# A two-block transformer forward pass: GpSimd's multiplications of a modulation chunk wait for each other one by one

## The edit

The four multiplications of a half were issued one behind the other, each counted, with one wait behind the fourth. Now each is waited for before the next is issued.

```diff
                 for k in range(k0, k0 + KT // 2):
-                    ch.mark(G.tensor_tensor(ada_late[:, k:k + 1, :], ada_late[:, k:k + 1, :],
-                                            along(c_silu[:, k:k + 1], CH), ALU.mult))
-                ch.wait()
+                    ch(G.tensor_tensor(ada_late[:, k:k + 1, :], ada_late[:, k:k + 1, :],
+                                       along(c_silu[:, k:k + 1], CH), ALU.mult))
```

## The program it belongs to

```python
mod = jax.nn.silu(c) @ ada_w + ada_b          # (1024) @ (1024, 6144), per layer
sh_m, sc_m, gt_m, sh_f, sc_f, gt_f = jnp.split(mod[:, None, :], 6, axis=-1)
h = rms_norm(x, norm_mix) * (1 + sc_m) + sh_m
...
x = x + gt_m * (jnp.concatenate([o_a, o_b, o_c], axis=-1) @ w_out)
h = rms_norm(x, norm_ffn) * (1 + sc_f) + sh_f
gate, up = jnp.split(h @ w_gate_up, 2, axis=-1)
return x + gt_f * ((jax.nn.silu(gate) * up) @ w_down)
```

## Where the time went without the edit

| what | value |
|---|---|
| time, median of 3 runs | 1512.59 us (1510.53 to 1513.15) |
| profiled execution, its own time | 1512.65 us |
| its span | 1510.8 us |
| TensorE matmuls busy | 1451.1 us (96%) |
| VectorE busy | 1015.4 us (67%) |
| ScalarE busy | 790.8 us (52%) |
| GpSimd busy | 309.1 us (20%) |
| GpSimd multiplications at L2862 | 64, 87.9 us busy |
| GpSimd additions at L2869 | 48, 106.2 us busy |

### Profiler output for the unedited kernel

One profiled execution on the slowest core, in us unless ns is written; L12 is line 12 of the kernel. 1 busy time (PEld: TensorE's weight loads), 2 busy tenths in 40 slices (PEclk: granted clock), 3 DMA queues, 4 the chain that ended last, 5 costly groups with the idle time before them and its releaser, 6 DMA issues.

```text
span 1510.8 us, 28634 instructions
## 1 busy us (share of the span) xinstructions
PE 1451.1 (96%) x11986; PEld 1340.0 (89%) x11986; DVE 1015.4 (67%) x1380; ACT 790.8 (52%) x1332; POOL 309.1 (20%) x194
## 2 busy tenths in 40 slices
PE   7998999999999989999999998999999999999997
PEld 3996689999889867999998997889998998999986
DVE  1786547977667855577556787568876646588754
ACT  3774555443357545454444554466554456565642
POOL 0002313999910132068000001100000001000000
PEclk9999989999999999999999998999999999999999
DMA  9555865665654554365444732264444534345442
GB/s 385 190 198 224 292 212 217 257 229 199 247 180 172 206 228 182 112 251 196 150 169 171 272 140 84 112 223 169 170 161 181 223 135 162 112 175 198 151 176 82
DMA packets 31934, 286.73 MB, mean 190 GB/s; under 512 B 3079, under 2 KB 11559, under 8 KB 12488
## 3 DMA queue, kind: packets, MB, share of 16 engines
q1 hardware_dynamic: 27400, 266.11, 47.2%
q0 software_dynamic: 2304, 16.78, 3.0%
q10 hardware_dynamic: 2112, 2.15, 0.5%
HBM read 283.92 MB, written 7.39 MB: 193 GB/s over the span
## 4 chain that ended last, share of the span: by engine, by line
PE 76%; DVE 9%; ACT 8%; issue 3%; DMA 2%; POOL 1%; SPq 0%; POOLq 0%; DVEq 0%; ACTq 0%
PE bank L687 16%; PE bank L689 16%; PE bank L688 16%; PE bank L1179 10%; PE bank L1180 5%; PE bank L1124 2%; ACT w_hi L1559 2%; PE bank L853 1%; DVE w_lo L2121 1%; PE bank L812 1%; PE bank L826 1%; DMA ring<-ada 1%; PE bank L841 1%; PE bank L866 1%; DVE h L2079 1%
## 5 line engine op out<-in xcount | busy, mean ns | idle before, releaser
L687 PE MATMUL bank<-hi_T,w_hi 128*128 128x256 f32 x2040 | 584.5, 286 | 7.9 <-DVE mix_lo L2148 4.0
L2121 DVE TENSOR_TENSOR w_lo<-ring,w_hi 128x2048 fp32r<-128x2048 f32 (+3 forms) x215 | 481.4, 2248 | 162.7 <-ACT w_hi L1559 160.6
L689 PE MATMUL bank<-hi_T,w_lo 128*128 128x256 f32 x2040 | 578.8, 284 | 0.0
L688 PE MATMUL bank<-h_lo,w_hi 128*128 128x256 f32 x1912 | 541.3, 283 | 0.0
L1559 ACT ACTIVATE w_hi<-ring 128x2048 fp32r<-128x2048 f32 (+3 forms) x215 | 370.5, 1725 | 243.7 <-PE bank L689 109.9
L687 PEld LDWEIGHTS bank<-hi_T,w_hi 128*128 128x128 f32 x2040 | 392.3, 192 | 14.0 <-DVE mix_lo L2148 4.5
L689 PEld LDWEIGHTS bank<-hi_T,w_lo 128*128 128x128 f32 x2040 | 392.5, 192 | 0.0
L688 PEld LDWEIGHTS bank<-h_lo,w_hi 128*128 128x128 f32 x1912 | 366.7, 192 | 0.6 <-issue 0.2
L1179 PE MATMUL bank<-act_both,w_hi 128*128 128x512 f32 x672 | 238.2, 398 | 1.3 <-DVE w_lo L2121 1.3
L1180 PE MATMUL bank<-act_both,w_lo 128*128 128x256 f32 x672 | 188.5, 281 | 0.0
L1179 PEld LDWEIGHTS bank<-act_both,w_hi 128*128 128x128 f32 x672 | 126.2, 188 | 30.7 <-DVE w_lo L2121 1.6
(11 more groups left out here) (299 smaller groups left out, 1934.2 us busy)
## 6 DMA issues: line engine op xcount, KB each, us to landing
ring<-w_gu SPq DMA_DIRECT2D x22, 2048.0 KB, 7.9
ring<-w_dn SPq DMA_DIRECT2D x32, 1408.0 KB, 5.9
ring<-w_up SPq DMA_DIRECT2D x22, 2048.0 KB, 7.8
ring<-ada SPq DMA_DIRECT2D x16, 2048.0 KB, 9.0
ring<-w_mix SPq DMA_DIRECT2D x9, 2048.0 KB, 7.7
arena<-ada POOLq DMA_DIRECT2D x16, 1024.0 KB, 6.3
ring<-even_in SPq DMA_DIRECT2D x8, 2048.0 KB, 7.9
ring<-odd_in SPq DMA_DIRECT2D x6, 2048.0 KB, 7.8
```

Source lines behind the costliest of these rows:

```text
L687: nc.tensor.matmul(out, wh, xh, start=start, stop=False)
L688: nc.tensor.matmul(out, wh, xl, start=False, stop=False)
L689: return nc.tensor.matmul(out, wl, xh, start=False, stop=stop)
L2121: V.tensor_tensor(w_lo[:, n % SLOTS, at], ring[:, n % SLOTS, at], w_hi[:, u % AHEAD, 0:size].bitcast(F32), ALU.subtract).then_inc(w_lo_rea ...
```

## Measured

Change in run time: +0.29%.

| | before | after |
|---|---|---|
| median, beside each other | 1511.84 us (12 executions) | 1516.03 us (12 executions) |
| profiled execution, its own time | 1512.65 us | 1519.53 us |
| its span | 1510.8 us | 1517.7 us |
| GpSimd busy | 309.1 us | 313.7 us |
| VectorE busy | 1015.4 us | 996.7 us |

One of the twelve executions after was disturbed (2336.09 us, at a granted clock of 0.556): it still counts in the median of 1516.03 us, the other eleven have a median of 1514.99 us, and the ratio is taken from those. That ratio is 1.0029 with a 95% interval of 1.0016 to 1.0042: 0.29% slower. (It is an estimate from all the executions compared, not the quotient of the two medians, which would be 1.0021.) The eleven run from 1513.1 to 1521.15 us, and the profiled one is among the slower, so its trace shows the mechanism at a larger size than the median.

What follows compares the result with a forecast made beforehand. TensorE was taken as the engine to hold up. A likely GpSimd delay of 3 us, less 1.1 us of slack, gave a stall of about 1.9 us; 1512.6 + 1.9 = 1514.5 us, range 1512.0 to 1516.8 us.

Steps and rivals of the forecast that it cites:

- The place: First layer's last GpSimd sum, ready at 421.19 us, read by TensorE at 422.27 us: slack 1.1 us, stall about 1.9 us.
- The size of a gap: Between GpSimd's multiplications: a waited one costs 1.12 us, 0.12 us more, making 0.37 us for a half chunk.
- The step that failed first: GpSimd's first layer: part of the gaps vanishes where VectorE stretches its work; delay likely 3 us, at most 4.4 us.
- Earlier sums have over ten microseconds in hand: First-layer sums before the last one: ready over ten microseconds before TensorE reads them, so their delay costs nothing.
- VectorE did profit: If VectorE profits from GpSimd's gaps, the time stays at 1512.6 us; no chance of its own was given.
- Nothing behind it absorbed the stall: Behind the late sum stand one down tile and the next layer's normalisation; the stall of about 1.9 us stays whole.
- The slower way that was named: No gap vanishes in the first layer: stall 3.3 us, time 1515.9 us; slower by over 0.2% had chance 0.30.
- Within 0.2%: Whole kernel: time changes by no more than 0.2% either way, chance 0.65.

## Review

### Why the prediction was right, and where its sum was off

It said 1514.5 us, 0.13% more, with a range of 1512.0 to 1516.8 us. The kernel took 1516.03 us against 1511.84 us (1514.99 us is the median of the eleven executions compared), and the ratio is 1.0029. "The stage" below is the time from the norm ahead of the first layer's up projection to the norm behind its down projection: 197.6 us before, 206.1 us in the profile after.

- **The place was right, and this is the main cause.** The change makes the last sum that GpSimd works out in the first layer (chunk 15) late, and TensorE, which had that sum 1.1 us before it needed it, stands still: 7.0 us in the profile after, none before. With TensorE reading the sum 8 us later, the kernel took 1515.29 us with the change and 1515.82 us without, and the stage 200.96 us and 202.06 us: no cost is seen when nobody waits. With the new waits in the first layer alone the stage grew by 8.5 us, as with the whole change; with those in the second alone it did not grow, and the kernel took 1510.26 us against 1510.77 us.
- **The size of a gap was right.** 0.12 us for each, 36 of them, make 4.3 us, and that is what is left of the 6.9 us of delay when the longer instructions (2.6 us) are taken off. That it is the draining and not the wait instruction was shown by waits that stood one multiplication behind: 1512.45 us, ratio 1.0005, not clear of 1.
- **The step that failed first** held that in the stretches where VectorE stretches GpSimd's work part of the gaps should vanish, so that the delay would be 3 us instead of 4.4. They did not vanish. A gap lets VectorE's split of the weights in ahead of the next multiplication. Multiplications of over 1.7 us rose from 7 to 17 of 48, such additions fell from 24 to 16 of 42, and GpSimd's instructions took 2.6 us more, not less: 6.9 us of delay. In the other kernels with gaps in the first layer they took 0.9 us (one gap in each half), 2.3 us (all gaps, first layer alone) and 0.3 us more (the sum read later). Traces of kernels without these gaps differ by up to 0.4 us, so the last is no more than noise; the term has no fixed size, and a gain was never seen.
- **The term that was left out: TensorE's clock.** The sum counted the stall alone. Behind the stall the granted clock was 0.50, the lower of two levels, and the read of the sum and the tile behind it took 1.1 and 1.8 us longer, 2.8 us together. The clock did not need a stall of 7 us to fall: one of 1.9 us, in the kernel with one more wait in each half, brought it down to 0.74 and 0.69 in the two 3 us stretches that followed.
- **The sum for the profiled execution** is then 6.9 us of delay, less 1.1 us of slack, plus 2.8 us of clock: 8.6 us, against 8.5 us that the stage grew. In the next layer's mixing part, up to its norm, 203.7 us instead of 205.3 us give 1.6 us back; that part took anything from 202.3 to 205.3 us in the eight traces, whatever the kernel, so this is no effect of the change.
- **"Earlier sums have over ten microseconds in hand" was wrong for one of them.** The sum of chunk 13 was ready 4.1 us before TensorE read it (368.39 and 372.49 us), and the change used that up: ready at 372.85 us, read at 372.90 us. With the waits in the first layer alone TensorE stood 1.4 us for it, and the granted clock fell to 0.50 from 374 to 377 us. In the two traces this cost the stage nothing, because TensorE only reached the later wait for chunk 15 later.
- **VectorE did profit, and it saved nothing.** The prediction named this as a way to the time of before. TensorE's one wait for VectorE's split in the stage, 1.3 us before, is gone after the change; TensorE then only reached the late sum 1.1 us sooner. Where the sum was read later, the profit shows: that is the stage of 200.96 us against 202.06 us.
- **Nothing behind it absorbed the stall**, as forecast: from the norm that follows the next layer's mixing to the end, the two traces differ by less than 0.3 us.
- **That the time lies in the range is in part luck.** The sum had 1.9 us of loss where the traced execution lost 8.5 us in the stage; what kept the time near was that the median execution lost less than the traced one. The slower way that was named, 1515.9 us with no gap vanishing, came close to 1516.03 us, but with a stall of 3.3 us and no clock in it. "Within 0.2%" had 0.65, and the ratio lies outside; its interval, 0.16 to 0.42%, leaves both open.

What stays open is the spread. Six of the eleven executions after took 1513.1 to 1515.0 us and five 1517.1 to 1521.2 us, and the mean granted clock was 0.988 to 0.989 in the first and 0.981 to 0.985 in the others. The kernel before is spread too (1507.54 to 1515.21 us). A smaller stall, or one behind which the clock did not fall, would fit the faster ones, but of the eleven only one, a slower one, was traced.

### What to carry to other kernels

An engine that is 20% busy can still be the one that is late: follow its results to the instruction that reads them, and compare the delay with the slack there, not with the engine's idle time. Small drains add up wherever the engine works through a serial list without waiting for anything else: 36 drains of 0.12 us used up a slack of 1.1 us four times over. When TensorE's stall is priced, add what it does to the clock behind it, and check whether the late result can be read a little later at no cost on another chain; here the later read cost about as much as it saved (ratio to the kernel before 1.0023 with it, 1.0029 without). And work out the slack of every result on the list, not of the last alone: here one of the middle ones had 4.1 us where over ten were assumed.

### What the runs showed of the hardware that was not expected

- Four GpSimd multiplications issued without a wait kept VectorE's split off for all four: it took 6.29 us, where a split that met none of them took 2.29 us. With a drain between them it took 3.32 us and the multiplication behind it 2.98 us instead of 1.05 us.
- A wait behind the second of four multiplications exposed as many of them (17 of 48 over 1.7 us) as one behind each.
- Behind a stall of TensorE of 1.9 us the granted clock was 0.74 and 0.69 in the next two stretches of 3 us, behind one of 1.4 us in another kernel it was 0.50 in the second such stretch, and behind the stall of 7.0 us it was 0.50 up to 433 us. A wait of 1.3 us before the change (for VectorE's split) left it at 1.00, so the length of the stall alone does not tell.
